# Conformer half of the output projection beside the scan, and weights of the first experts fetched into freed slots

### What does this kernel compute?

```python
h = rmsnorm(x); proj = h @ W_in
# group A: gated delta rule, 4 heads x 128, chunks of 64, a scan of 8 steps over a state
v_new = u_c - w_c @ state
o_c   = qd_c @ state + intra_c @ v_new
state = state * gt_c + kt_c.T @ v_new
out_a = gated_rmsnorm(o, w, silu(z))            # 512 columns
# group B: conformer convolution
u = silu(layernorm(causal_dwconv(a * sigmoid(b), width 31)))   # 512 columns
x = x + concat(out_a, u) @ W_out                # 1024 x 1024
# top-4-of-32 experts on xn = rmsnorm(x)
logits = xn @ w_router + b_router; gates = softmax(top4(logits))
y = sum over experts of gate * ((up + 1) * gate_in * sigmoid(1.702 * gate_in)) @ w_down[e] + b_down[e]
out = rmsnorm(x + y)
```

### Which lines change?

The conformer pieces of all four tiles are multiplied first, between the scan's steps (`conf_out`); VectorE adds their sums to the residual rows (`conf_add`), and the delta-rule pieces are a second group of matmuls (`mix_out`) whose sums `residual` adds. `op_done` and `x2_ready` count four conformer halves and then four others. The slots of the conformer rows of W_out (6 and 7) take the pieces 6 and 7 of the second expert after the conformer halves. The first expert's pieces 6 and 7 get homes of their own, `convbuf` and `qkbuf`; `xn`, `xnT`, the scratch of the square and the down bias move to other buffers for that. The second down piece is issued sooner. The calls on TensorE, ScalarE and VectorE behind the scan are put in a new order.

```diff
         lmaskc = {2: lmask2c, 4: lmask4c, 8: lmask8c, 16: lmask16c, 32: lmask32c}
         lmasksc = view(dslots, o0 + 2 * CHUNK, 5, CHUNK)
         assert o0 + 9 * CHUNK <= 4 * SLOT
-        xn = view(convbuf, 0, 2, D)
+        xn = view(zrows, 0, 2, D)
         thbuf = convbuf[:, 2 * (SEQ + CONV - 1):]
         o0 = 2 * D
         onehot = rows[:, o0:o0 + T * GROUPS * P // 2].bitcast(BF16)
...
         tg = rows[:, o0:o0 + T * E * 3].bitcast(BF16)
         qT = [qkbuf[:, 2 * SEQ * i:2 * SEQ * i + SEQ] for i in range(2)]
         kT = [qkbuf[:, 2 * SEQ * i + SEQ:2 * SEQ * (i + 1)] for i in range(2)]
-        xnT = [view(qkbuf, D * i, KC, P) for i in range(2)]
+        xnT = [view(wq, D * i, KC, P) for i in range(2)]
         vT = vbuf[:, :]
         intraT = view(intra, 0, H, T, CHUNK)
         zr = view(zrows, 0, T, QK)
...
         assert off[0] <= 2048, off[0]
         lgT = vbuf[:, 0:P]
         GT = vbuf[0:E, :]
-        bdn = qkbuf[0:E, 0:D]
+        bdn = ffnw[0:E, :]
         ab_sb = thbuf[:, 0:SEQ]
         prow = qkbuf[0:52, 0:CF]
...
                   view(ring, 6 * SLOT, T, D)]
         xT_first = view(sqbuf, 0, GROUPS, KC * GROUP)
-        EARLY = {4: rows[:, 0:SLOT], 5: wq[:, SLOT:2 * SLOT]}
+        EARLY = {4: rows[:, 0:SLOT], 5: wq[:, SLOT:2 * SLOT], 6: convbuf[:, 0:SLOT], 7: qkbuf[:, 0:SLOT]}
         bank = [ctx.enter_context(nc.psum_tensor(f"bank{i}", [P, 512], F32)) for i in range(8)]
         xn_dram = nc.dram_tensor("xn_rows", [NR_ROWS, D], F32, kind="Internal").ap()
...
         slot_in = [sem(f"slot_in{i}") for i in range(12)]
         param_in, gate_in, bias_in, late_in, wr_in = (sem(n) for n in
                                                       ("param_in", "gate_in", "bias_in", "late_in", "wr_in"))
-        early_in, first_in = sem("early_in"), sem("first_in")
+        early_in = {4: sem("early_in4"), 6: sem("early_in6")}
+        first_in = sem("first_in")
         plane_in = [sem(f"plane_in{k}") for k in range(TOP_K - 1)]
         last_out, scattered_last = sem("last_out"), sem("scattered_last")
         added = sem("added")
...
         fss_ready, fin_ready, pool_step, landed = (sem(n) for n in ("fss_ready", "fin_ready", "pool_step",
                                                                     "landed"))
         router_ready, rows_known = sem("router_ready"), sem("rows_known")
-        norm_halved, csum_ready = sem("norm_halved"), sem("csum_ready")
+        csum_ready = sem("csum_ready")
         class Own:
...
                 e = i % E if i is not None else E - 2
                 sp.dma_start(view(dslots, u * SLOT, 2, D), down_rows(e, u)).then_inc(slot_in[8 + u], 16)
+            def early(c):
+                sp.dma_start(EARLY[c], rows_of(0, c)).then_inc(early_in[c - c % 2], 16)
+
+            sp.wait_ge(kv_turned, H)
+            sp.wait_ge(qd_ready, H)
+            early(7)
             sp.wait_ge(proj_done, NT)
             for t in range(T):
                 sp.dma_start(x2[:, t, :], x2d[t * P:(t + 1) * P, :]).then_inc(tile_in[t], 16)
...
                 gate_up(0, c)
             sp.wait_ge(cmix_ready, CT)
             down(0, 0)
+            sp.wait_ge(proj_dve, CT + T)
+            early(6)
+            sp.wait_ge(op_done, T)
+            for c in (6, 7):
+                gate_up(1, c)
+            down(0, 1)
             sp.wait_ge(su_done, 2 * T)
             for c in (4, 5):
-                sp.dma_start(EARLY[c], rows_of(0, c)).then_inc(early_in, 16)
-            sp.wait_ge(op_done, T)
-            for c in (6, 7):
-                gate_up(0, c)
-            for i in range(2):
-                sp.wait_ge(xn_out[i], 16 * T // 2)
+                early(c)
+            sp.wait_ge(op_done, 2 * T)
             for c in (4, 5):
                 gate_up(1, c)
             sp.wait_ge(first_in, 32)
             sp.wait_ge(gathered, 32)
-            for u in range(1, 4):
+            for u in range(2, 4):
                 down(0, u)
             sp.wait_ge(route_ready, 1)
             m = visits_less_two(sp)
-            for c in (0, 1, 2, 3, 6, 7):
+            for c in range(4):
                 sp.wait_ge(gu_used, c + 1)
                 gate_up(1, c)
             with sp.Fori(2, m + 1) as i:
...
             def mixT_copy(t):
                 act.wait_ge(mix_turned, t + 1)
                 if t >= 2:
-                    act.wait_ge(op_done, t - 1)
-                if t == 0:
-                    act.wait_ge(norm_halved, 1)
+                    act.wait_ge(op_done, T + t - 1)
                 A(mixT[t % 2], view(bank[6], 0, H, P), ACT.Copy, scale=normhalf).then_inc(mixT_ready, 1)
             def x2_square(t):
-                act.wait_ge(x2_ready, t + 1)
-                own.mark(A(zrows[:, 0:D], x2[:, t, :], ACT.Square, accum_out=ss2[:, t:t + 1]))
+                act.wait_ge(x2_ready, T + t + 1)
+                own.mark(A(sqbuf[:, 0:D], x2[:, t, :], ACT.Square, accum_out=ss2[:, t:t + 1]))
                 own.settle()
             def x2_rstd(t):
...
                     o_rstd(n // 2 - 1)
             mixT_copy(2)
             o_rstd(T - 1)
-            act.wait_ge(mix_ready, T)
             x2_square(0)
             x2_rstd(0)
             xnT_copy(0)
             x2_square(1)
             x2_rstd(1)
+            lgT_copy(0)
             mixT_copy(3)
-            lgT_copy(0)
-            x2_square(2)
-            x2_rstd(2)
             xnT_copy(1)
             top_exp(0)
             lgT_copy(1)
+            x2_square(2)
+            x2_rstd(2)
             xnT_copy(2)
             top_exp(1)
             lgT_copy(2)
...
             dve.wait_ge(masks_ready, 1)
             dve.wait_ge(late_in, 16)
-            V.tensor_scalar(normhalf, normcol, 0.5, None, ALU.mult).then_inc(norm_halved, 1)
+            own.mark(V.tensor_scalar(normhalf, normcol, 0.5, None, ALU.mult))
             own.mark(V.tensor_copy(tri16, trif))
             own.mark(V.tensor_copy(ones16, ones))
             for s in range(NT + 1):
...
             def residual(t):
                 pair = PAIRS[t % 2]
+                dve.wait_ge(op_done, T + t + 1)
+                dve.wait_ge(x2_ready, t + 1)
+                own.mark(V.tensor_tensor(x2[:, t, 0:HALF], pair[0][:, :], x2[:, t, 0:HALF], ALU.add))
+                own.mark(V.tensor_tensor(x2[:, t, HALF:D], pair[1][:, :], x2[:, t, HALF:D], ALU.add))
+                own.settle()
+                dve.sem_inc(x2_ready, 1)
+
+            def conf_add(t):
+                pair = PAIRS[t % 2]
                 dve.wait_ge(op_done, t + 1)
                 dve.wait_ge(tile_in[t], 16)
-                own.mark(V.tensor_tensor(x2[:, t, 0:HALF], pair[0][:, :], x2[:, t, 0:HALF], ALU.add))
-                own.mark(V.tensor_tensor(x2[:, t, HALF:D], pair[1][:, :], x2[:, t, HALF:D], ALU.add))
-                own.settle()
-                dve.sem_inc(x2_ready, 1)
+                V.tensor_tensor(x2[:, t, 0:HALF], pair[0][:, :], x2[:, t, 0:HALF], ALU.add)
+                V.tensor_tensor(x2[:, t, HALF:D], pair[1][:, :], x2[:, t, HALF:D], ALU.add).then_inc(x2_ready, 1)
             def normed(t):
                 dve.wait_ge(rstd2_ready, t + 1)
...
             state(1)
             new_values(2)
             state(2)
+            conf_add(0)
+            new_values(3)
             out_sums(0)
-            new_values(3)
             state(3)
+            conf_add(1)
+            new_values(4)
             out_norm(0)
-            new_values(4)
             out_gate(0)
             state(4)
+            conf_add(2)
+            new_values(5)
             out_sums(1)
-            new_values(5)
             state(5)
             out_norm(1)
             new_values(6)
             out_gate(1)
             state(6)
+            conf_add(3)
+            new_values(7)
             out_sums(2)
-            new_values(7)
             state(7)
             out_norm(2)
             out_gate(2)
...
             own.settle()
             dve.sem_inc(tg_ready, 1)
-            residual(2)
             route(0)
             gates_of(0)
-            normed(2)
+            residual(2)
             route(1)
             gates_of(1)
+            normed(2)
             route(2)
             gates_of(2)
             residual(3)
...
                     ins = TR(bank[6][:, h * P:(h + 1) * P], osb[t % 2][:, h, :], ident)
                 ins.then_inc(mix_turned, 1)
-            def outp(t, k0, k1):
-
-                pair = PAIRS[t % 2]
-                for k in range(k0, k1):
-                    kc, half = divmod(k, 2)
-                    c = (kc + H) % KC
-                    if k == 0 and t >= 2:
-                        pe.wait_ge(x2_ready, t - 1)
-                    if k == 0 and t == 0:
+            def w_out_rows(c, half):
+                return view(ring, (4 + c // 2) * SLOT, 2, D)[:, c % 2, half * HALF:(half + 1) * HALF]
+
+            conf_at = [0]
+
+            def conf_out(n):
+
+                for _ in range(n):
+                    t, k = divmod(conf_at[0], KC)
```

(94 more changed lines are left out.)

### What does the profiler show before the change?

The page is one execution under the profiler, slowest core; times in us unless marked ns, Lnnn a source line. Parts: engine busy times, 40 slices in busy tenths (PEclk is TensorE's granted clock), DMA queues, the critical chain, the costliest instruction groups (busy, mean ns, idle before and its releaser), DMA issues.

```text
span 1416.8 us, 32879 instructions
## 1 busy us (share of the span) xinstructions
PE 1250.0 (88%) x12814; PEld 536.1 (38%) x12815; DVE 686.5 (48%) x1360; ACT 221.9 (16%) x439; POOL 320.5 (23%) x432
## 2 busy tenths in 40 slices
PE   6997999999699999899989899788987987989992
PEld 3443445565324344233433333233332332333331
DVE  2898776343643355334444433344443333453428
ACT  3104445412200001000001100000010000000112
POOL 5001102000322224222223313222233222222321
PEclk9998999999899999999999999999999999999996
DMA  9211000132489999999999999999999999999996
GB/s 299 88 60 60 31 31 2 44 165 89 161 313 404 419 419 418 419 420 420 419 420 420 416 421 419 420 420 419 420 419 418 421 420 419 420 419 419 393 412 243
DMA packets 86446, 455.34 MB, mean 321 GB/s; under 512 B 16316, under 2 KB 26612, under 8 KB 37222
## 3 DMA queue, kind: packets, MB, share of 16 engines
q1 hardware_dynamic: 71766, 434.18, 75.2%
q0 software_dynamic: 11568, 18.92, 3.6%
q10 hardware_dynamic: 3072, 1.69, 0.5%
HBM read 445.02 MB, written 14.81 MB: 325 GB/s over the span
## 4 chain that ended last, share of the span: by engine, by line
PE 52%; DMA 34%; DVE 10%; issue 2%; ACT 2%; SPq 1%; DVEq 0%; POOL 0%; POOLq 0%; ACTq 0%
DMA ring<-in_w_gate_up_dram 34%; PE bank L2102 25%; PE bank L2156 9%; DVE dslots L1109 5%; PE bank L1769 5%; PE bank L1953 4%; PE bank L1764 2%; DVE hbuf L1669 1%; PE bank L1837 1%; PE bank L1844 1%; PE bank L1918 1%; PE bank L2088 1%; PE bank L1922 1%; PE bank L1901 0%; PE bank L2066 0%
## 5 line engine op out<-in xcount | busy, mean ns | idle before, releaser
L2102 PE MATMUL bank<-ring,wq 128*32 128x512 f32 x4992 | 574.4, 610 | 86.8 <-DMA ring<-in_w_gate_up_dram 84.6
L2102 PEld LDWEIGHTS bank<-ring,wq 128*32 128x32 f32 x4992 | 162.3, 112 | 458.6 <-issue 457.0
L2156 PE MATMUL bank<-dslots,intra 128*32 128x256 f32 x5056 | 282.3, 379 | 4.4 <-DMA dslots<-in_w_down_dram 4.2
L1482 DVE TENSOR_REDUCE small<-bank 128x4 f32<-128x8 f32 x33 | 5.5, 166 | 435.1 <-PE bank L2066 435.1
L2156 PEld LDWEIGHTS bank<-dslots,intra 128*32 128x32 f32 x5056 | 164.8, 110 | 129.4 <-issue 28.6
L1000 ACT ACTIVATE zrows<-intra 128x1024 f32<-128x1024 f32 x31 | 32.8, 1058 | 826.0 <-DVE intra L1575 826.0
L1769 PE MATMUL bank<-hbuf,ring 128*128 128x512 f32 x320 | 153.7, 622 | 0.0
L616 POOL COPY idx_in<-idx 128x4 int32 (+1 forms) x32 | 11.9, 370 | 584.6 <-DVE wq L1460 562.7
L1547 DVE STREAM_TRANSPOSE wq<-bank 128x512 f32<-128x512 f32 x124 | 77.8, 685 | 72.3 <-PE bank L2102 72.3
L621 POOL DMA_INDIRECT wq<-xn_rows,idx_in x82 | 101.1, 1233 | 44.3 <-POOL idx_in L616 28.0
L1109 DVE SCALAR_TENSOR_TENSOR dslots<-dslots,small 128x512 f32<-128x512 f32 x120 | 93.2, 777 | 3.3
(11 more groups left out here) (294 smaller groups left out, 865.0 us busy)
## 6 DMA issues: line engine op xcount, KB each, us to landing
ring<-in_w_gate_up_dram SPq DMA_DIRECT2D x254, 1024.0 KB, 25.0
dslots<-in_w_down_dram SPq DMA_DIRECT2D x124, 1024.0 KB, 26.2
ring<-in_w_in_dram SPq DMA_DIRECT2D x12, 1024.0 KB, 14.5
ring<-in_w_out_dram SPq DMA_DIRECT2D x4, 1024.0 KB, 4.8
ring<-in_w_down_dram SPq DMA_DIRECT2D x4, 1024.0 KB, 24.5
dslots<-y_rows SPq DMA_DIRECT2D x2, 2048.0 KB, 19.8
rows<-in_x_dram SPq DMA_DIRECT2D x4, 512.0 KB, 6.8
hbuf<-in_x_dram SPq DMA_DIRECT2D x4, 512.0 KB, 5.4
```

The lines of the kernel that those rows point to most:

```text
L2102: ins = M(bank[g][GROUP * j:GROUP * (j + 1), :], x[:, g, c * GROUP:(c + 1) * GROUP], w[:, :, j * QD:(j + 1) * QD], start=(c == 0), stop=(c ...
L2156: ins = M(b[GROUP * j:GROUP * (j + 1), col:col + QD], actT[:, g, c * GROUP:(c + 1) * GROUP], w[:, cc, j * QD:(j + 1) * QD], start=(c == 0 ...
```

### How long did it take before?

| what | value |
|---|---|
| median of 3 runs | 1418.07 us |
| the profiled execution | 1418.57 us, span 1416.8 us |
| PE busy | 1250.0 us (88%) |
| DVE busy | 686.5 us (48%) |
| DMA read and written | 445.02 MB and 14.81 MB, 325 GB/s over the span |
| chain of waits that ended last, by engine | PE 52%, DMA 34%, DVE 10% |
| gate-up pieces, issue to landing | 254 of 1024 KB, median 25.0 us |

### Faster or slower?

New time over old: 1.0035, so close to no change.

The changed kernel takes 1422.76 us (median of 6 runs, 1421.83 to 1424.09), the kernel before 1417.63 us in the same comparison (6 runs, 1417.03 to 1420.13). The ratio is 1.0035, with a 95% interval of 1.0025 to 1.0045: slower by 3.5 to 6.4 us.

A forecast was written before the change was run, and what follows sets the result against it. TensorE was taken to bound the stage ahead of the visits, the weight stream the kernel after it. Residual wait less possible projection and gather gains gave +0.5 to +1 us, earlier fetches nothing: 1418.5 us, range 1414.0 to 1422.0.

The forecast's parts named there:

- Worth of the earlier fetches: Weight stream: about 3 MB fetched sooner, 7.5 us at 419 GB/s, look worthless and only lengthen later idle time.
- The end follows the first visit: Expert visits: slot releases keep their distance from the first visit's start, so the end shifts as that visit does.
- The wait of the last residual: VectorE behind the scan: two matmuls (1.7 us) cover a 3.2 us routing, so the last residual waits 1.5 to 2 us.
- The sum: Predicted shift of the first visit, all terms together: +0.5 to +1 us.
- the end of the projection: TensorE's last projection matmul: still ends near 372 us, at most 1 us sooner, with about 1 us idle per stretch.
- Up to 1 us gained in the gather: Gather ahead of the first visit: a less loaded queue may return up to 1 us.
- the second term: Wait of the last residual behind the third tile's routing on VectorE: 1.5 to 2 us.

The follow-up runs named there:

- the kernel with both repairs: Changed kernel with the fourth tile's residual inside the third's routing and its mix turned ahead of a projection matmul: 1420.67 us against 1418.52 us, ratio 1.0013.

### Why was the prediction wrong?

The change came out 5.1 us slower (1422.76 against 1417.63 us) where no change was forecast. The main cause is the chain behind the output projection, which now delays the first expert visit (the first matmul with an expert's weights) by 4.1 us. Most of it, 3.0 us, comes from the last residual sum, which stands behind the routing of the third tile on VectorE, and from TensorE's clock, which falls while it waits for that sum. With the residual moved into the middle of that routing, and nothing else of the changed kernel touched, it took 1419.60 us against 1418.33 us of the kernel before.

- **Worth of the earlier fetches: right.** The prediction held that 3 MB of weights fetched sooner save nothing, since the stream's last low, near 420 us, ends when the second visit frees slots, and that comes with the first visit. In the changed kernel the queues moved 4 GB/s from 420 to 424 us, where they had moved 211. With all fetches put back to their late places the kernel took 1422.10 us, against 1418.33 us of the kernel before. From the first visit to the end it is 1025.6 us with the early fetches and 1026.3 us before. That is 0.7 us, where 3 MB at 419 GB/s would be 7.5 us, and other kernels with late fetches took 1025.7 and 1026.2 us.
- **The end follows the first visit: right.** Over seven kernels the stretch from the first visit to the end lies between 1024.8 and 1026.3 us.
- **The wait of the last residual, 1.5 to 2 us: right.** It started 1.67 us after the last projection matmul, against 0.04 us before.
- **A step that failed: what TensorE does after such a wait.** The sum had no term for it. The wait makes TensorE's pause 3.06 us instead of 1.44 us; the granted clock behind it is 0.50 (1.2 GHz), and the last tile's turn (its transpose) takes 1.97 us instead of 1.09 us, its logits 1.08 us instead of 0.70 us. From the residual's start to the last routing it takes 6.37 us instead of 4.95 us: 1.4 us more. With three unused matmuls of 0.86 us in the pause the turn took 1.09 us again, from the residual's start to the last routing it took 5.11 us, and the kernel 1420.81 us against 1422.76 us. The Trainium skill, TensorE: Matmul & The Clock Gate, Part 1 (What's actually happening), has the clock gated by activity, with 1.2 GHz as the idle state and 2.4 GHz as the busy one; by that rule the pause itself costs the rate of what follows it, and the trace agrees (0.50 behind the long pause, 1.00 where matmuls filled it). The long pause is not the only way to the low level: the kernel before is at 0.50 from 376 us on too, there under the logits. What the change lost is that the turn and the logits came behind the fall and not mostly ahead of it.
- **The other step that failed: the end of the projection, wrong by its sign.** It was to come up to 1 us sooner, since TensorE had idle time to fill; it came 1.0 us later. The turn of the last mix (the delta-rule output of the fourth tile) and the first tile's logits turn now stand next to each other, and the second waits 0.87 us for ScalarE's copy of the first. With the residual moved the stretch of the projection matmuls took 87.98 us, with a matmul put between the two turns as well 87.47 us; it was 88.24 us in the changed kernel and 87.22 us before.
- **Up to 1 us gained in the gather: not there.** The step of the chain that waits for the gathered rows is 2.84 us long (2.81 before), and from the last routing to the first visit it takes 13.43 us (13.40 before).

The sum as it should have been: 1.0 us (projection) + 1.6 us (residual) + 1.4 us (clock) = 4.0 us, against the 4.07 us by which the first visit came later. The forecast had 0.5 to 1 us: the second term, 1.5 to 2 us, less about 1 us that the end of the projection or the gather was to give back, and neither did. The cause can also be made without the change: with two more projection matmuls of the kernel before ahead of the third logits turn, it took 1420.51 us against 1418.33 us.

Two things stay open. The timed difference of the changed kernel (5.1 us, 3.5 to 6.4) is 1 us above the delay of its first visit, while the two profiled executions end 3.4 us apart; the runs of one kernel are spread over 2 to 6 us, and no run here takes that apart. And the kernel with both repairs did not reach the kernel before (1420.67 against 1418.52 us); in its profile the first visit is still 1.2 us late, 0.95 us of it behind the last projection matmul, where the clock fell before the logits. Its pause was as short as with the residual alone moved (1.46 and 1.44 us), and there the logits ran at the full clock; with one profile of each kernel, no run shows whether the difference lies in the kernel or in the execution.

### What carries over to other kernels?

Data fetched into idle queue time gains little if the queue runs dry once more before it becomes the limit (0.7 us at most here): look for its last low, and for what frees the buffers there. When work is moved out of the stretch between two chains, count what stays behind to cover the other engine's work: here four matmuls (3.4 us) had covered the 3.2 us of a routing, and two (1.7 us) do not. A wait of TensorE near the end of a stage can cost more than its length: here the small operations behind it ran at the lower clock, which added 1.4 us to a wait grown by 1.6 us.

### What did the runs show that was not expected?

Matmuls whose result nobody uses made the changed kernel faster: three of 0.86 us took the stretch from the last projection matmul to the first visit from 21.47 to 19.90 us, 1.3 us of it behind the start of the last residual.

The same pause does not always end in the same clock. With a pause of 1.44 us the last tile's logits ran at the full clock (0.65 us), in another kernel with a pause of 1.46 us at the lower one (1.08 us). The Trainium skill, TensorE: Matmul & The Clock Gate, Part 1 (What you observe), has the point at which the clock rises vary from run to run; whether its fall does so too no run here shows, since these are one execution each of two kernels.

TensorE's calls ahead of the scan's first projection matmul are the same in all seven kernels, yet that matmul starts at 284.87 to 286.56 us, so a start time read from one execution is compared with another only after the offset at a common point is taken off.
